# Expert weights in a hybrid decoder step: loads, waits and releases by half a slot

## The diff under test

Each unit is loaded by two transfers: one for the first 2048 values of each partition, one for the rest. Each half has semaphores of its own for landing and for release, 12 of each in place of 6. TensorE waits twice in a unit and releases twice. ScalarE's waits on a release now name the second half. The order of the matmuls and the places in SBUF are unchanged.

```diff
-    ld_e = [sem(f"ld_e{j}") for j in range(6)]
-    used = [sem(f"used{j}") for j in range(6)]
+    ld_e = [sem(f"ld_e{j}") for j in range(12)]
+    used = [sem(f"used{j}") for j in range(12)]
...
+    HALF = UNIT // 2
+
+    def load_half(eng, e, u, v):
+
+        src = (w_gate, w_up)[u % 2][at(e), u // 2] if u < 8 else w_down[at(e), u - 8]
+        to = (u % 6) * UNIT + v * HALF
+        eng.dma_start(ring[:, to:to + HALF], src.rearrange("e p n -> p (e n)")[:, v * HALF:v * HALF + HALF]
+                      ).then_inc(ld_e[2 * (u % 6) + v], 16)
+
     def load_unit(eng, e, u):
-
-        src = (w_gate, w_up)[u % 2][at(e), u // 2] if u < 8 else w_down[at(e), u - 8]
-        eng.dma_start(ring[:, (u % 6) * UNIT:(u % 6 + 1) * UNIT], src.rearrange("e p n -> p (e n)")).then_inc(ld_e[u % 6], 16)
+        for v in range(2):
+            load_half(eng, e, u, v)
...
                 for u in range(12):
-                    sp.wait_ge(used[u % 6], 2 * b + u // 6)
-                    load_unit(sp, e, u)
+                    for v in range(2):
+                        sp.wait_ge(used[2 * (u % 6) + v], 2 * b + u // 6)
+                        load_half(sp, e, u, v)
...
-                        pe.wait_ge(ld_e[u % 6], 32 * b + 16 * (u // 6) + 16)
                         for k in range(4):
+                            if k % 2 == 0:
+                                pe.wait_ge(ld_e[2 * (u % 6) + k // 2], 32 * b + 16 * (u // 6) + 16)
...
-                            if k == 3:
-                                m.then_inc(used[u % 6], 1)
+                            if k % 2:
+                                m.then_inc(used[2 * (u % 6) + k // 2], 1)
...
-                    pe.wait_ge(ld_e[u % 6], 32 * b + 32)
                     for k in range(2):
+                        pe.wait_ge(ld_e[2 * (u % 6) + k], 32 * b + 32)
...
-                    m.then_inc(used[u % 6], 1)
+                        m.then_inc(used[2 * (u % 6) + k], 1)
...
-                act.wait_ge(used[7 % 6], 2 * b + 2)
+                act.wait_ge(used[2 * (7 % 6) + 1], 2 * b + 2)
...
-                act.wait_ge(used[11 % 6], 2 * b + 2)
+                act.wait_ge(used[2 * (11 % 6) + 1], 2 * b + 2)
```

More of the change, by code:

```diff
@@ L1962, in _ @@
             for u in range(6, 12):
-                sp.wait_ge(used[u % 6], 1)
-                load_unit(sp, 0, u)
+                for v in range(2):
+                    sp.wait_ge(used[2 * (u % 6) + v], 1)
+                    load_half(sp, 0, u, v)
             with sp.Fori(1, n) as b:
```

## The program it belongs to

```python
def run_block(args):
    toks, e = args
    xb = h[toks]                                     # rows of 2048 values
    act = jax.nn.silu(xb @ w_gate[e]) * (xb @ w_up[e])   # 2048 -> 1024
    return act @ w_down[e]                           # 1024 -> 2048
yb = lax.map(run_block, (row_tok.reshape(n_blocks, MOE_BLOCK), block_e))
y = yb.reshape(R, D) * row_w[:, None].astype(yb.dtype)
return jnp.zeros_like(h).at[row_tok].add(y.astype(h.dtype))
```

## The kernel as it stood

| What | Value |
|---|---|
| median of 3 runs | 1826.43 us (1825.72 to 1826.79) |
| profiled execution | 1823.64 us, span 1821.9 us |
| PE busy | 1716.2 us, 94% |
| matmuls of gate and up (L2012) | 489.7 us busy, idle before 22.4 us, most of it for `ring<-in_w_up` |
| matmuls of down (L2046) | 227.5 us busy, no idle before |
| DMA, all queues | 573.95 MB, mean 315 GB/s |
| loads of the expert weights | 3 x 64 of 2048.0 KB, 18.7 to 21.8 us from issue to landing |

### Profiler output for the unedited kernel

How to read it: one execution, slowest core, us unless ns; L and a number is a source line. 1 busy time by engine, 2 the same in 40 slices (tenths; PEclk the granted TensorE clock), 3 DMA queues, 4 the chain that set the end, 5 groups by cost and what they waited for, 6 DMA issues and landing times.

```text
span 1821.9 us, 27614 instructions
## 1 busy us (share of the span) xinstructions
PE 1716.2 (94%) x11073; PEld 914.1 (50%) x11073; DVE 509.0 (28%) x1224; ACT 302.3 (17%) x680; POOL 307.9 (17%) x475
## 2 busy tenths in 40 slices
PE   3799999999999999998999999999999999999996
PEld 1357666666666666774453543534435344353342
DVE  1226145545655562115101102011010120111204
ACT  2001123323333231104000100011001101011003
POOL 0021012202222122000102304013031040220401
PEclk8899999999999999999999999999999999999998
DMA  9985277665776664831799999999999999999994
GB/s 305 404 312 161 73 217 234 198 201 198 248 223 187 218 194 130 267 135 47 326 428 427 428 427 429 428 428 429 428 429 428 428 428 429 428 429 428 428 428 185
DMA packets 173848, 573.95 MB, mean 315 GB/s; under 512 B 11811, under 2 KB 103293, under 8 KB 148227
## 3 DMA queue, kind: packets, MB, share of 16 engines
q1 hardware_dynamic: 169582, 563.93, 79.6%
q0 software_dynamic: 3040, 5.90, 1.1%
q10 hardware_dynamic: 1175, 3.40, 0.7%
HBM read 567.78 MB, written 5.65 MB: 315 GB/s over the span
## 4 chain that ended last, share of the span: by engine, by line
PE 39%; DMA 8%; issue 4%; ACT 1%; DVE 1%; POOL 0%; DVEq 0%; POOLq 0%
PE PS L2012 17%; PE PS L2046 11%; DMA ring<-in_w_up 8%; PE PS L1450 5%; PE PS L2000 4%; PE PS L1990 1%; PE PS L2036 1%; ACT xs L2082 0%; DVE x L2184 0%; ACT xs L2081 0%; DVE x L2202 0%; POOL pw L2228 0%; POOL x L2255 0%; DVEq L1936 0%; DVEq L1949 0%
## 5 line engine op out<-in xcount | busy, mean ns | idle before, releaser
L2012 PE MATMUL PS<-ring,xt 128*64 128x512 f32 x2048 | 489.7, 599 | 22.4 <-DMA ring<-in_w_up 12.3
L2012 PEld LDWEIGHTS PS<-ring,xt 128*64 128x64 f32 x2048 | 194.5, 137 | 284.2 <-issue 190.3
L2046 PE MATMUL PS<-ring,att 128*64 128x512 f32 x1024 | 227.5, 593 | 0.0
L770 PE MATMUL PS<-ring 128*64 128x320 f32 (+1 forms) x1134 | 218.6, 436 | 3.2 <-DMA ring<-in_w_in 2.7
L2242 POOL TENSOR_TENSOR x<-x,tmp 128x512 f32<-128x512 f32 (+1 forms) x84 | 106.4, 1267 | 593.1 <-DVE tmp L2140 593.1
L2046 PEld LDWEIGHTS PS<-ring,att 128*64 128x64 f32 x1024 | 116.8, 137 | 95.6 <-issue 58.3
L2140 DVE TENSOR_TENSOR tmp<-PS,catT 128x512 f32<-128x512 f32 (+1 forms) x84 | 57.8, 689 | 277.4 <-PE PS L2000 277.4
L2151 DVE TENSOR_TENSOR sgt<-sgt,PS 128x512 f32<-128x512 f32 x16 | 11.0, 687 | 411.3 <-ACT sgt L2088 411.3
L770 PEld LDWEIGHTS PS<-ring 128*64 128x64 f32 (+1 forms) x1134 | 96.4, 148 | 44.9 <-issue 10.7
L1450 PE MATMUL PS<-h,pick 128*64 128x512 f32 x408 | 107.6, 601 | 1.7 <-DVE pick L1462 1.7
L1593 PE MATMUL PS<-catT,ring 128*128 128x320 f32 x384 | 104.5, 433 | 0.0
(11 more groups left out here) (475 smaller groups left out, 1821.5 us busy)
## 6 DMA issues: line engine op xcount, KB each, us to landing
ring<-in_w_up SPq DMA_DIRECT2D x64, 2048.0 KB, 20.3
ring<-in_w_gate SPq DMA_DIRECT2D x64, 2048.0 KB, 18.7
ring<-in_w_down SPq DMA_DIRECT2D x64, 2048.0 KB, 21.8
ring<-in_w_ada SPq DMA_DIRECT2D x43, 2048.0 KB, 10.7
ring<-in_w_in SPq DMA_DIRECT2D x28, 1024.0 KB, 8.1
ring<-in_w_out SPq DMA_DIRECT2D x16, 1024.0 KB, 9.5
catT<-in_w_ada SPq DMA_DIRECT2D x5, 2048.0 KB, 11.5
ring<-in_w_in SPq DMA_DIRECT2D x1, 3072.0 KB, 20.6
```

What stands on the lines that cost most here:

```text
L770: m = nc.tensor.matmul(PS[r, j, 0:T], wbuf[:, j, k, r], hT[:, k, :], start=(k == 0), stop=(k == KT - 1), skip_group_check=True)
L2012: m = nc.tensor.matmul(PS[C * g:C * g + C, c, :], xt[:, 4 * q + k, :], unit(u, FE)[:, k, 512 * g:512 * g + 512], start=(q == 0 and k == 0) ...
L2046: m = nc.tensor.matmul(PS[C * (c % 2):C * (c % 2) + C, 4 + c // 2, :], att[:, 2 * (q % 2) + k, q // 2, :], unit(u, D)[:, k, 512 * c:512 * ...
```

## Timing with the edit

New time over old: 1.0051, so slower.

The changed kernel takes 1835.04 us (median, 1834.27 to 1837.88) against 1826.5 us (1825.72 to 1826.79) for the kernel before in the same comparison: 8.5 us more, ratio 1.0051 with a 95% interval of 1.0036 to 1.0066, which is 6.6 to 12.1 us.

The account below looks back on a forecast made before the run. The prediction took expert-stage transfers at 428 GB/s as the bound. Smaller packets cost 10 to 14.5 us, the two ends save 3.8 us, net 6 to 11 us more: 1833 us, range 1821 to 1843.

Parts of the forecast that it names:

- all 186 that follow the preloaded ones: Expert stage: about 186 slots of 2,097,152 bytes follow in one stream, 4.90 us each at 428 GB/s, some 911 us.
- What bounds the stage: Expert stage, from about 875 us to near the end: transfers set the pace, DMA engines never free, 428 GB/s.
- earlier release buys nothing in the middle of the stream: Middle of the expert stage's stream: the queue is already full, so releasing half a slot sooner saves nothing.
- The saving at the two ends of the stream: Expert stage: about 2 us at the first slot's release and 1.8 us at the last slot, together 3.8 us.
- The cost of a packet: Expert weight stream: 6.6 to 9.7 ns for each packet, so 8 KB packets add 10 to 14.5 us.
- the forecast's own net of 6 to 11: Whole kernel: packet cost of 10 to 14.5 us against 3.8 us saved, 6 to 11 us more.
- The forecast's strongest rival: Early loads are slow for places read, not packet size; expert stream stays at 428 GB/s, 1822.6 us; no separate chance given.

## Looking back

### Why the prediction was right

The kernel became slower because its expert stage is a stream of transfers at full rate, and the change cut that stream's packets from 16 KB to 8 KB: a unit of 2 MB takes 4.970 us in place of 4.895, and 182 units lie between the first refill and the last wait (the forecast counted all 186 that follow the preloaded ones), 182 x 0.075 = 13.7 us. With packets of 8 KB alone, every unit still one transfer, waited for and released whole, a unit took 4.971 us and the kernel 1836.13 us against 1823.96.

- What bounds the stage was read rightly: the transfers, with the DMA engines busy at a share of 1.01 before and after. The forecast said that earlier release buys nothing in the middle of the stream. It put transfers into a queue that was already full: 2 MB had waited and moved for 18.7 to 21.8 us from issue to landing, and 1 MB then took 22.2 to 24.9 us. The rate did not rise; it fell from 428 to 422 GB/s. TensorE's gaps became shorter and more numerous (at the end of a pair of blocks 0.55 us before a half, 1.25 us before a whole unit).

- The saving at the two ends of the stream, where half a slot is released sooner and half a unit can be worked on sooner, was sized rightly, at 3.8 us. With the halves and without them, at the same packet size, the first refill came 1.95 us sooner after the first matmul, and the end 1.68 us sooner after the last wait: 3.6 us.

- The cost of a packet had been put at 6.6 to 9.7 ns, from the loads early in the kernel, which move 407 to 415 GB/s in packets of about 4 KB. (The 415 stands in no row shown, and worked out again from the forecast's own figures it gives about 6.0 ns and not 6.6.) It is 9.4 ns, near the upper bound, shown at two doses: 8 packets more a unit for each engine cost 75 ns, and with gate and up in packets of 4 KB, 16 more on the mean cost 150 ns. That makes 13.7 us where 10 to 14.5 had been allowed for, and 13.7 less 3.6 is 10.1 us. Measured were 8.5 us, with an interval of 6.6 to 12.1, and forecast 6.5, at the low end of the forecast's own net of 6 to 11. That 1833 came within 2 us of the measured 1835.04 is in part luck; the terms of the sum are what the runs bear out.

- The Trainium skill, "DMA: Bandwidth & Descriptors", section "Why small descriptors are slow (HBM only)", tells of a fixed overhead for each packet, with a descriptor (one piece of a transfer) of 256 bytes as its example, and holds that joining descriptors is only worth it up to that size. The trace agrees that there is a fixed cost. No run here joins descriptors, but larger ones still gained far above that size: on a full queue 9.4 ns a packet are 1.5% between 8 and 16 KB.

- The forecast's strongest rival was that the loads early in the kernel are slow for the places that they read and not for their packets; then the rate would have stayed at 428 GB/s and the kernel taken 1822.6 us. It fell: the rate went to 422. The early loads' 4 KB packets took 164.8 ns on the mean, and those of the expert weights, once these came in 4 KB packets too, 164.1 ns. Nor did the places that the change itself reads matter: halves that lie together in HBM gave 4.971 us a unit, as halves read at a step of 16 KB gave 4.970.

- That the second transfer of a unit might cost something had not been priced apart. It costs nothing that can be seen: 4.971 us a unit with one transfer of 8 KB packets and 4.970 with two. The Trainium skill, "DMA: Bandwidth & Descriptors", section "Anatomy of one DMA — SWDGE (gpsimd) path", calls the semaphore's write itself essentially free on trn2, on the path of transfers issued from GpSimd; the trace agrees for these, which SyncE issued.

- Seen in the profiles alone, the difference is 13.3 us and not 8.5. The first matmul of the expert stage came 2.75 us later in the profiled execution of the changed kernel, although its transfers and matmuls up to 823 us stand within 0.1 us of the other's. What differs is TensorE's granted clock in the routing work between, 0.88 of full speed against 1.00 from 820 to 840 us and 0.80 against 0.84 from 840 to 862. Just after it the order turned: 1.00 against 0.55 from 866 to 870 us, so that the kernel before lost its clock behind its first matmul and not ahead of it. That the change has no part in this is likely and not shown: a kernel with whole units in 4 KB packets began even later, at 872.33 us, and one with whole units in 8 KB packets at 867.28, one profile each.

### What to carry to other kernels

Where transfers over all 128 partitions keep the DMA engines at a busy share of 1.01 in every stretch, as here, the length of the stream is bytes plus a price for each packet. The share alone does not tell it: transfers to 64 partitions showed 1.01 too, at half the rate. Before splitting a transfer along the row of a partition, count the packets that it adds for each engine and multiply: here 8 x 9.4 ns a unit over 182 units, 13.7 us, against the 3.6 us that the halves saved at the two ends together. If the ends are worth having, they call for halves at the first refill and the last units only; this was not tried.

### What the runs showed of the hardware that was not expected

- In a full queue two transfers of 1 MB cost no more than one of 2 MB in packets of the same 8 KB (4.970 and 4.971 us), while more packets do cost, even at 8 KB.

- Two transfers of 64 partitions each, one behind the other in the queue, moved 218 GB/s against 428 for the same bytes over 128 partitions, with the DMA engines at a busy share of 1.01 in both. A loss had been allowed for, not that it would be half. The Trainium skill, "SBUF — State Buffer", section "Door 1: The DMA port swizzle (why `[64,N]` ≈ `[32,N]`)", says that partitions 0 to 63 reach only 8 of the 16 ports into SBUF, and gives about 218 GB/s as what they approach in large transfers; the trace agrees, with 218. The Trainium skill, the same page, section "Can I just issue two DMAs to hit both halves?", says that two transfers, one for each half, are not joined; the trace agrees here too, since the other half's transfer was always queued behind and the rate stayed at 218 GB/s.

- TensorE's granted clock differed between executions in the stretches where the engine has to wait. Nine executions of the kernel before ran from 1818.62 us, at a mean granted clock of 0.990, to 1827.6 us, at 0.982. In its profiled execution, the granted clock was 0.60 of full speed from 870 to 874 us, most of the time at the lower level of 1.2 GHz, after a routing stage in which TensorE was busy for 17.57 of the 22 us from 840 to 862; in the changed kernel, busy there for 17.15 us, it was 1.00 from 870 to 874 us, the level of 2.4 GHz. At the end it was the other way round. After the same 2.19 us of waiting for ScalarE, 8 matmuls took 5.34 us in the changed kernel (granted clock 0.72 from 1810 to 1816 us) and 3.64 us in the kernel before (1.00 from 1798 to 1802 us):

```profile
1810.75 5.34 PE L2083 MATMUL PS<-ysb,pwt 128*64 128x512 f32 x8 [2.19 <-ACT ysb L2108]
```

```profile
1798.76 3.64 PE L2072 MATMUL PS<-ysb,pwt 128*64 128x512 f32 x8 [2.19 <-ACT ysb L2097]
```

With the 1.70 us lost here the changed kernel's tail is only 0.40 us shorter than that of the kernel before. Without such a loss, the tail with halves that lie together in HBM was 1.68 us shorter than that with whole units in packets of the same size.
